# A two-block fp32 model on one core: the order of work in the norms, and half of the z projections moved among the state-space convolutions

**Profile.** How to read it: one execution, slowest core, us unless ns; L and a number is a source line. 1 busy time by engine, 2 the same in 40 slices (tenths; PEclk the granted TensorE clock), 3 DMA queues, 4 the chain that set the end, 5 groups by cost and what they waited for, 6 DMA issues and landing times.

```text
span 2663.8 us, 50233 instructions
## 1 busy us (share of the span) xinstructions
PE 2417.8 (91%) x21276; PEld 2332.5 (88%) x21276; DVE 1650.6 (62%) x2550; ACT 1278.8 (48%) x1876; POOL 315.6 (12%) x174
## 2 busy tenths in 40 slices
PE   8999898976999999999889778999897899878998
PEld 8998887866999999999778768999886899867997
DVE  6655654577676666556555676666556676656774
ACT  5446523543454454465334534444443665445663
POOL 0003211221000000023112210000000240000420
PEclk9999999998999999999999979999997999988999
DMA  6655511442456656547213423575551466522663
GB/s 211 185 182 162 178 51 54 144 143 72 156 178 190 189 183 190 183 144 212 66 48 124 141 92 123 183 216 183 157 156 33 137 196 190 149 83 64 190 186 116
DMA packets 393883, 388.93 MB, mean 146 GB/s; under 512 B 25446, under 2 KB 390972, under 8 KB 392380
## 3 DMA queue, kind: packets, MB, share of 16 engines
q1 hardware_dynamic: 390128, 371.45, 45.8%
q10 hardware_dynamic: 3532, 14.28, 1.6%
HBM read 384.46 MB, written 1.17 MB: 145 GB/s over the span
## 4 chain that ended last, share of the span: by engine, by line
PE 71%; DVE 16%; ACT 8%; issue 3%; DMA 1%; POOL 0%; ACTq 0%; SPq 0%; DVEq 0%
PE psum L698 20%; PE psum L699 20%; PE psum L700 19%; DVE w_lo L539 3%; ACT w_hi L530 3%; DVE psum L945 3%; PE psum L1220 2%; DVE ssm_w L1659 1%; ACT psum L924 1%; DVE pad L933 1%; DMA raw<-in_w_in 1%; PE psum L1226 1%; PE psum L2402 1%; PE psum L1580 1%; PE psum L1288 1%
## 5 line engine op out<-in xcount | busy, mean ns | idle before, releaser
L698 PE MATMUL psum<-x_hi,w_hi 128*128 128x256 f32 (+1 forms) x3936 | 1136.2, 289 | 67.9 <-DVE w_lo L539 31.3
L539 DVE TENSOR_TENSOR w_lo<-raw,w_hi 128x1024 fp32r<-128x1024 f32 (+1 forms) x618 | 738.4, 1203 | 604.7 <-ACT w_hi L530 602.5
L699 PE MATMUL psum<-x_lo,w_hi 128*128 128x256 f32 (+1 forms) x3936 | 1112.4, 283 | 0.0
L700 PE MATMUL psum<-x_hi,w_lo 128*128 128x256 f32 (+1 forms) x3936 | 1111.6, 282 | 0.0
L530 ACT CAST w_hi<-raw 128x1024 fp32r<-128x1024 f32 x720 | 722.9, 1025 | 333.4 <-PE psum L700 309.2
L698 PEld LDWEIGHTS psum<-x_hi,w_hi 128*128 128x128 f32 (+1 forms) x3936 | 759.5, 193 | 86.6 <-issue 38.2
L699 PEld LDWEIGHTS psum<-x_lo,w_hi 128*128 128x128 f32 (+1 forms) x3936 | 754.5, 192 | 1.9
L700 PEld LDWEIGHTS psum<-x_hi,w_lo 128*128 128x128 f32 (+1 forms) x3936 | 755.1, 192 | 0.4
L539 POOL TENSOR_TENSOR w_lo<-raw,w_hi 128x1024 fp32r<-128x1024 f32 x102 | 252.5, 2477 | 1813.6 <-ACT w_hi L530 1813.6
L698 PE MATMUL psum<-hid_hi,w_hi 128*128 128x256 f32 x1056 | 294.5, 279 | 0.8 <-DVE hid_lo L2575 0.8
L699 PE MATMUL psum<-hid_lo,w_hi 128*128 128x256 f32 x1056 | 294.3, 279 | 0.0
(11 more groups left out here) (319 smaller groups left out, 2967.0 us busy)
## 6 DMA issues: line engine op xcount, KB each, us to landing
raw<-in_w_in SPq DMA_DIRECT2D x448, 256.0 KB, 3.0
raw<-in_ffn_w_in SPq DMA_DIRECT2D x352, 256.0 KB, 3.3
raw<-in_ffn_w_out SPq DMA_DIRECT2D x176, 256.0 KB, 3.2
raw<-in_w_up SPq DMA_DIRECT2D x176, 256.0 KB, 3.2
raw<-in_w_down SPq DMA_DIRECT2D x88, 256.0 KB, 3.1
raw<-in_ssm_w_branch SPq DMA_DIRECT2D x64, 256.0 KB, 3.2
ssm_spread<-row_scratch ACTq DMA_DIRECT2D x8, 1024.0 KB, 4.8
raw<-in_dn_w_branch SPq DMA_DIRECT2D x32, 256.0 KB, 2.9
```

The source lines that it names most:

```text
L539: eng.tensor_tensor(k.lo[b % RING][:, 0:n], k.raw[b % RING][:, 0:n], k.hi[b % RING][:, 0:n].bitcast(F32), ALU.subtract).then_inc(k.lo_made ...
L698: nc.tensor.matmul(out, wh, xh, start=start, stop=False, skip_group_check=True)
L699: nc.tensor.matmul(out, wh, xl, start=False, stop=False, skip_group_check=True)
L700: return nc.tensor.matmul(out, wl, xh, start=False, stop=stop, skip_group_check=True)
```

**Starting point.**

| what | value |
|---|---|
| time, median of 3 | 2663.08 us (2659.35 to 2670.1) |
| the profiled execution, its own time and its span | 2665.07 us, 2663.8 us |
| PE busy | 2417.8 us, 91% of the span |
| DVE busy, ACT busy, POOL busy | 1650.6 us (62%), 1278.8 us (48%), 315.6 us (12%) |
| share of the chain that ended last, by engine | PE 71%, DVE 16%, ACT 8%, issue 3% |
| mean granted TensorE clock | 0.95 |

**Reference program.**

```python
def first_block(x, ...):
    h = x
    for l in range(DEPTH):                                  # DEPTH = 2
        h = h + 0.5 * swiglu(rms_norm(h, ffn1_norm[l]), ffn1_w_in[l], ffn1_w_out[l])
        u = rms_norm(h, mix_norm[l])
        (z_s, xbc, dt_s, qkv, z_d, b_d, a_d, gate_s, gate_d) = jnp.split(u @ w_in[l], split_points, axis=-1)
        y_s = mamba2_branch(z_s, xbc, dt_s, ssm_conv_w[l], ...)   # conv over xbc; z_s (2048 columns) gates
        y_d = deltanet_branch(qkv, z_d, b_d, a_d, dn_conv_w[l], ...)
        merged = (jax.nn.sigmoid(gate_s) * (y_s @ ssm_w_branch[l])
                  + jax.nn.sigmoid(gate_d) * (y_d @ dn_w_branch[l]))
        h = h + merged @ w_out[l]
        h = h + 0.5 * swiglu(rms_norm(h, ffn2_norm[l]), ffn2_w_in[l], ffn2_w_out[l])
    return rms_norm(h, final_norm)

def second_block(x, ...):
    for l in range(DEPTH):
        h = rms_norm_2(x, ln_mix_pre[l])
        x = x + rms_norm_2(hybrid_mixer(h, ...), ln_mix_post[l])
        h = rms_norm_2(x, ln_ffn_pre[l])
        x = x + rms_norm_2(conv_ffn(h, w_up[l], conv_w[l], conv_b[l], w_down[l]), ln_ffn_post[l])
    return x
```

**Modification.** Four things are altered. The sums of squares of a norm count on a semaphore line of their own (`norm_sum`), apart from the line of the low parts of x. TensorE waits for the low part of each pair of x's chunks just ahead of the first matmul that reads it, where it waited for both pairs of a block at the block's start. At the norms behind a residual block and at the final norm, ScalarE squares a pair before it copies it, VectorE adds the squares of the first three pairs alone and TensorE adds those of the last pair to the sum by two more matmuls with ones; VectorE then finishes a pair of x's chunks (multiply, add, low part) before the next but one and adds squares after all four. In the mixer of the first model, `mix_z` has 4 units of z in place of 8, with one piece at every other step of the delta rule, and the other 4 units are mixed among the 12 convolution units in `mix_b`.

```diff
--- before.py
+++ after.py
@@ -158,8 +158,9 @@
 
 
 NORM_ACT = ("hi0", "sq0", "hi1", "sq1", "hi2", "sq2", "hi3", "sq3", "ln", "rs")
-NORM_DVE = ("lo0", "lo1", "sum1", "lo2", "sum2", "lo3", "sum3", "fold")
-SUMS = ("sum1", "sum2", "sum3", "fold")
+NORM_DVE = ("lo0", "lo1", "lo2", "lo3")
+NORM_SUMS = ("sum1", "sum2", "sum3", "fold")
+SUMS = ("sum1", "sum2", "fold")
 DELTA_PE = ("sums", "turned", "kk", "qk", "ut", "mp1", "mt1", "mu1", "mp2", "mt2", "mu2", "mp3", "mt3",
             "mu3", "mp4", "mt4", "mu4", "mp5", "mu5", "wt", "un", "s0", "o0", "ws1", "s1", "o1", "ws2", "s2", "o2",
             "ws3", "o3", "osum")
@@ -208,7 +209,7 @@
         self.io_pe = line("turned_pe", ("x0", "x1", "x2", "x3", "out0", "out1"))
         self.io_dve = line("turned_dve", ("h0", "h1", "h2", "h3", "out0", "out1"))
         self.norm_act, self.norm_dve = line("norm_act", NORM_ACT), line("norm_dve", NORM_DVE)
-        self.norm_pe = line("norm_pe", ("summed",))
+        self.norm_pe, self.norm_sum = line("norm_pe", ("summed",)), line("norm_sum", NORM_SUMS)
         self.added = line("added", ("b0", "b1", "b2", "b3"))
         self.ffn_act, self.ffn_dve = line("ffn_act", ("gate", "hi")), line("ffn_dve", ("gs", "us", "mult", "lo"))
         self.conv_act, self.silu_act = line("conv_act", ("tap0", "tap1")), line("silu_act", ("out",))
@@ -246,7 +247,7 @@
             "oin_dve", ("lo0", "lo1", "lo2", "lo3"))
         self.fin_act, self.fin_dve = line("final_act", ("sq0", "sq1", "sq2", "sq3")), line(
             "final_dve", ("h0", "h1", "h2", "h3"))
-        self.post_act, self.post_pe = line("post_act", ("y0", "y1", "y2", "y3")), line(
+        self.post_act, self.post_pe = line("post_act", ("sq0", "y0", "sq1", "y1", "sq2", "y2", "sq3", "y3")), line(
             "post_pe", ("summed",))
         self.sums_act = line("sums_act", ("ln", "rs"))
         self.post_dve = line("post_dve", ("n0", "add0", "n1", "add1", "n2", "add2", "n3", "add3"))
@@ -440,9 +441,9 @@
         w = io["w_in"]
         p.run(f"mix_a{l}", [p.unit(w, l, None, ND, x, "small", (l,), k.small_dve, "raw", (COL_DT, COL_B))]
               + mixed(w, l, (COL_QKV, DCONV, "dn_cw", k.qkv), (COL_ZD, DH * DK, "silu", k.zd)))
-        p.run(f"mix_z{l}", plain(w, l, COL_Z, SI, "late", k.z))
-        p.run(f"mix_b{l}", [p.unit(w, l, COL_XBC + 256 * i, ND, x, "ssm_cw", (2 * i, k.xbc), k.silu_act, "out")
-                            for i in range(SCONV // 256)])
+        p.run(f"mix_z{l}", plain(w, l, COL_Z, SI // 2, "late", k.z))
+        p.run(f"mix_b{l}", mixed(w, l, (COL_XBC, SCONV, "ssm_cw", k.xbc),
+                                 (COL_Z + SI // 2, SI // 2, "silu", k.z[:, SI // 256:, :])))
         p.run(f"mix_c{l}", plain(w, l, COL_GS, 2 * D, "late", k.gates))
         p.run(f"branch_s{l}", branch(io["ssm_w_branch"], l, SI // P, ys, "s"))
         p.run(f"branch_d{l}", branch(io["dn_w_branch"], l, DH, yd, "d"))
@@ -723,14 +724,13 @@
         nc.tensor.wait_ge(old.line.sem, old.line.on(old.rnd, old.step))
     hi, lo = pe_weights(k, w)
     xh, xl, first, n = blk.src
-    for c in range(first, first + n):
-        if ready:
-            line, rnd, step = ready(c)
-            if w.passed.get(line, 0) < line.on(rnd, step):
-                w.passed[line] = line.on(rnd, step)
-                nc.tensor.wait_ge(line.sem, line.on(rnd, step))
     for t in range(2):
         for c in range(n):
+            if ready and t == 0:
+                line, rnd, step = ready(first + c)
+                if w.passed.get(line, 0) < line.on(rnd, step):
+                    w.passed[line] = line.on(rnd, step)
+                    nc.tensor.wait_ge(line.sem, line.on(rnd, step))
             at = c * 256 + t * P
             ins = three(nc, bank[:, t * S:t * S + S], hi[:, at:at + P], lo[:, at:at + P], xh[:, first + c, :],
                         xl[:, first + c, :], blk.start and c == 0 and t == 0, blk.stop and c == n - 1)
@@ -777,7 +777,7 @@
 
 
 def dve_pre_sum(k, n, p):
-    nc, a, d = k.nc, k.norm_act, k.norm_dve
+    nc, a, d = k.nc, k.norm_act, k.norm_sum
     if p == 0:
         return
     nc.vector.wait_ge(a.sem, a.on(n, f"sq{p}"))
@@ -794,7 +794,7 @@
 def pe_pre(k, n):
 
     def sums():
-        k.nc.tensor.wait_ge(k.norm_dve.sem, k.norm_dve.on(n, "fold"))
+        k.nc.tensor.wait_ge(k.norm_sum.sem, k.norm_sum.on(n, "fold"))
         k.nc.tensor.matmul(k.bank(6)[:, 0:S], k.ones[:, :], k.tmp[:, 0, :], start=True, stop=True).then_inc(
             k.norm_pe.sem, k.norm_pe.one(n, "summed"))
     return sums
@@ -1001,10 +1001,11 @@
 
     for b in range(*k.stage[name]):
         if k.blocks[b].stop:
-            u, n = k.units[k.blocks[b].unit], w.round("unit")
+            u = k.units[k.blocks[b].unit]
             a = flat(dst[:, u.arg[0]:u.arg[0] + 2, :])
             for _ in range(gap):
                 yield
+            n = w.round("unit")
             k.nc.scalar.wait_ge(k.unit_dve.sem, k.unit_dve.on(u.rnd, "out"))
             k.nc.scalar.activation(a, a, fn).then_inc(k.unit_act.sem, k.unit_act.one(n, "out"))
 
@@ -1019,7 +1020,7 @@
 
 
 def beside_delta(i):
-    return 1
+    return 1 - i % 2
 
 
 def beside_attention(i):
@@ -1916,23 +1917,28 @@
 
 
 def dve_sum(k, n, p, ready):
+
     nc, d = k.nc, k.sums_dve
-    if p == 0:
+    if p in (0, 3):
         return
     nc.vector.wait_ge(*ready)
     if p > 1:
         nc.vector.wait_ge(d.sem, d.on(n, f"sum{p - 1}"))
     nc.vector.tensor_tensor(k.tmp[:, 0:2, :], k.tmp[:, 0:2, :], k.tmp[:, two(p), :], ALU.add).then_inc(
         d.sem, d.one(n, f"sum{p}"))
-    if p == 3:
-        nc.vector.wait_ge(d.sem, d.on(n, "sum3"))
+    if p == 2:
+        nc.vector.wait_ge(d.sem, d.on(n, "sum2"))
         nc.vector.tensor_tensor(k.tmp[:, 0, :], k.tmp[:, 0, :], k.tmp[:, 1, :], ALU.add).then_inc(
             d.sem, d.one(n, "fold"))
 
 
 def pe_sum(k, n):
-    k.nc.tensor.wait_ge(k.sums_dve.sem, k.sums_dve.on(n, "fold"))
-    k.nc.tensor.matmul(k.bank(6)[:, 0:S], k.ones[:, :], k.tmp[:, 0, :], start=True, stop=True).then_inc(
+    nc, (line, r) = k.nc, (k.post_act, n - 1) if n else (k.fin_act, 0)
+    nc.tensor.wait_ge(k.sums_dve.sem, k.sums_dve.on(n, "fold"))
+    nc.tensor.matmul(k.bank(6)[:, 0:S], k.ones[:, :], k.tmp[:, 0, :], start=True, stop=False)
+    nc.tensor.wait_ge(line.sem, line.on(r, "sq3"))
+    nc.tensor.matmul(k.bank(6)[:, 0:S], k.ones[:, :], k.tmp[:, 6, :], start=False, stop=False)
+    nc.tensor.matmul(k.bank(6)[:, 0:S], k.ones[:, :], k.tmp[:, 7, :], start=False, stop=True).then_inc(
         k.post_pe.sem, k.post_pe.one(n, "summed"))
 
 
@@ -1970,17 +1976,13 @@
                                                  k.scale[:, 1, :], ALU.mult, ALU.mult)
         ins.then_inc(k.fin_dve.sem, k.fin_dve.one(0, f"h{p}"))
 
-    def after(p):
+    scaled(0)
+    for p in range(4):
+        if p < 3:
+            scaled(p + 1)
         dve_pre_lo(k, 3 * L, p, gain)
+    for p in range(4):
         dve_pre_sum(k, 3 * L, p)
-    scaled(0)
-    scaled(1)
-    after(0)
-    after(1)
-    scaled(2)
-    scaled(3)
-    after(2)
-    after(3)
 
 
 
@@ -2464,16 +2466,17 @@
     if p == 0:
         nc.scalar.preload_act_table_set(LN_EXP)
     nc.scalar.wait_ge(k.mm_done, u.done)
+    nc.scalar.activation(k.tmp[:, two(p), :], b, FN.Square).then_inc(a.sem, a.one(u.rnd, f"sq{p}"))
     for j in range(2):
-        nc.scalar.activation(k.y[:, 2 * p + j, :], b[:, j, :], FN.Copy, scale=gain(2 * p + j))
-    nc.scalar.activation(k.tmp[:, two(p), :], b, FN.Square).then_inc(a.sem, a.one(u.rnd, f"y{p}"))
+        ins = nc.scalar.activation(k.y[:, 2 * p + j, :], b[:, j, :], FN.Copy, scale=gain(2 * p + j))
+    ins.then_inc(a.sem, a.one(u.rnd, f"y{p}"))
     return
     yield
 
 
 def dve_y(k, u):
     p = u.arg[0]
-    dve_sum(k, 1 + u.rnd, p, (k.post_act.sem, k.post_act.on(u.rnd, f"y{p}")))
+    dve_sum(k, 1 + u.rnd, p, (k.post_act.sem, k.post_act.on(u.rnd, f"sq{p}")))
     return
     yield
 
@@ -2483,25 +2486,24 @@
     nc, d = k.nc, k.post_dve
     nc.vector.wait_ge(k.sums_act.sem, k.sums_act.on(1 + n, "rs"))
 
-    def add(p):
+    def times(p):
         by = k.scale[:, 1, :].unsqueeze(1).to_broadcast([P, 2, S])
         nc.vector.tensor_tensor(k.y[:, two(p), :], k.y[:, two(p), :], by, ALU.mult).then_inc(d.sem, d.one(n, f"n{p}"))
+
+    def add(p):
         nc.vector.wait_ge(d.sem, d.on(n, f"n{p}"))
         nc.vector.tensor_tensor(k.h[:, two(p), :], k.h[:, two(p), :], k.y[:, two(p), :], ALU.add).then_inc(
             d.sem, d.one(n, f"add{p}"))
-
-    def after(p):
+    times(0)
+    for p in range(4):
+        add(p)
+        if p < 3:
+            times(p + 1)
         if nxt:
             dve_pre_lo(k, 3 * L + n + 1, p, gain_of(k, nxt))
+    if nxt:
+        for p in range(4):
             dve_pre_sum(k, 3 * L + n + 1, p)
-    add(0)
-    add(1)
-    after(0)
-    after(1)
-    add(2)
-    add(3)
-    after(2)
-    after(3)
 
 
 def act_post(k, n, nxt):
```

**Predicted.** It took PE to bound the delta rule and a DVE and ACT loop to pace the convolutions. Mixer 16, squares 7 and low parts 1 summed to 24 us faster: 2640 us, range 2620 to 2657 us.

**Outcome.** The kernel now needs 0.79% less time.

The changed kernel takes 2643.08 us (median of 6, 2639.0 to 2647.25) against 2662.68 us before (median of 6): a ratio of 0.9921, 95% interval 0.9905 to 0.9938, so 19.6 us or 0.8% faster. Its profiled execution took 2642.92 us and has a span of 2641.4 us.

The account below looks back on a forecast made before the run.

Parts of the forecast that it names:

- The main cause: Mixer of the first model: PE holds nearly every delta-rule step, busy 146.5 of 167 us; among convolutions only 73.6 of 88.
- the mixer's term: Mixer, moving four z units to the convolution stage: 8 us a layer gained, 16 us in all.
- the norms' 8 us: Norms: 7 us from earlier sums of squares and 1 us from the waits for x's low parts.
- The delta stage: Beside the delta rule: 28.5 us a layer of pieces leave, 60% gained, 17 us; the rest becomes PE waits.
- The convolution stage: Among the state-space convolutions: receives the four z units, about 97 us against 88 us, 9 us more a layer.
- The net of the mixer: Delta stage's 17 us gain less convolution stage's 9 us growth: 8 us a layer, 16 us in all.
- the earlier sums of squares: At five norms, PE's 13.0 us of waits for folded squares: about 1.4 us less from each, 7 us.
- The waits for x's low parts: PE's 27.3 us at the norms change little: first pair sooner, second later; counted as 1 us gained.

**Why the prediction was right, and where it was not.**

The prediction was 2640 us, 23 us faster, and the kernel took 2643.08 us, 19.6 us faster (0.9905 to 0.9938 of the time before). The main cause is the one it named: TensorE's own work sets the stage of the delta rule, and half of the z projections were taken out of it and put where TensorE had idle time. With the placement of the units alone changed, the kernel was at 0.9936 (0.9913 to 0.9959), 17 us faster; with the norms' part alone it was at 1.0007 (0.9992 to 1.0023), no gain. That the sum came out so near is in part luck: the mixer's term was too small and the norms' 8 us, which their part did not bring, made up for it.

**The delta stage: right mechanism, term too small.** The prediction took 28.5 us of matmul pieces out of each layer and counted 60% of it, 17 us, on the thought that the pieces had covered the latency of ScalarE and VectorE. The stage is 21.4 and 20.4 us shorter in the two layers, about 73%; over all traces it took 155.9 to 157.9 us with the old placement (six stages) and 132.7 to 135.7 us with the new (eight), 22.6 us less in the mean, 79%. In the levels of the triangular inverse nearly nothing was covered. The chain that ended last, in order of time, of the kernel before (start us, us, what), one level:

```profile
351.92 2.01 PE psum L1220 x64
...
354.82 1.08 PE psum L1220 x32
...
356.80 2.01 PE psum L1220 x64
```

The same of the changed kernel:

```profile
347.69 2.08 PE psum L1221 x64
349.77 0.32 PE psum L699
...
350.66 1.08 PE psum L1221 x32
351.74 0.01 issue
351.75 2.08 PE psum L1221 x64
```

A level took 4.88 us (351.92 to 356.80) and takes 4.06 us (347.69 to 351.75): 0.82 us is gained of the 0.89 us that a piece of six matmuls takes, and between the 32 and the 64 matmuls, where a piece stood, the engine now waits 0.01 us. Of the 28.5 us, 7.2 us were not gained in the first layer: PE is busy for only 23.6 us less (140.82 to 117.18 us), with the stage's granted clock down from 0.95 to 0.93, and idle for 2.3 us more (15.8 to 18.1 us). So less than a tenth of the 28.5 us turned into waits, where the prediction had put 40%. Where the remaining pieces stand matters little: put at every step until they ran out, they made the stage 4.1 and 2.5 us longer, where it varies by 3 us between traces, with the granted clock down to 0.89 in the first layer's stage.

**The convolution stage: right, with the term 2 to 3 us too small.** The prediction let the stage grow by 9 us a layer for 192 matmuls more (22.5 us at 0.117 us); it grew by 11.8 and 11.3 us. Before, a convolution unit came every 6.93 us for 5.6 us of matmuls, paced by a loop through VectorE and ScalarE. Two things pay for the added units: a unit of z between convolutions adds only 3.35 us, and four SiLUs of z fewer stand behind the convolutions, each of which stretches the loop from 6.41 to 6.93 us; 4 times 3.35 less 4 times 0.52 is 11.3 us. That the mixture itself would be what pays was tried: with the z units behind the convolutions the kernel was at 0.9913 (0.9891 to 0.9934), no slower, since the stage grew by 4.2 us more and the stage behind it was 4.0 us shorter.

**The net of the mixer** was predicted at 8 us a layer, 16 us in all. In the profiled executions the two stages give 9.6 and 9.1 us, 18.7 us in all, and 17.6 us with the state-space stage behind them; over all traces the mean is 10.2 us a layer.

**The norms: this step failed.** The prediction counted 7 us for the earlier sums of squares, from five waits of 2.6 us, and 1 us for x's low parts. The first half happened: TensorE ended the sum of squares 3.6 us after the last matmul ahead of it without the change and mostly 2.1 us with it: 1.5 to 2.0 us sooner at four norms and 0.75 us at the final norm. The waits for x's low parts, which the prediction let "change little", fell by 3.6 us (27.3 to 23.7 us). The failed step is that it stopped there: it looked at the first wait behind the sum and put at nothing what VectorE's new order does to the weight blocks behind it. ScalarE and VectorE now take turns pair by pair, with 2.1 us of idle time on VectorE, and the sums of squares at the end of the order run into GpSimd's subtractions for the weights: at the norms ahead of the two convolutional FFNs one of three sums takes 2.83 us in place of 0.68, beside the fold, which takes 2.49 us in place of 0.42 in either order. VectorE's own subtraction for a weight block is then 4.3 us late against the old order, and TensorE waits for it: in the second model its waits for the weights' low parts rose from 2.0 to 10.2 us with the norms' part alone, and were 3.9 us with VectorE's old order.

With the early sums kept and VectorE's old order put back, the norms' part gave 11.6 us (ratio 0.9957, 0.9941 to 0.9974), where with the new order it gave nothing (1.0007). Between the two orders that is some 13 us; their traces have 10.3 us of it by the 240th matmul behind each norm (4.6, 2.2 and 4.2 us at the three norms between parts of the second model, 0.7 us the other way at the final norm of the first). Of the 11.6 us, some 8 us can be located (1.1 to 2.0 us at each of the five norms), in a single execution at the top of that kernel's times with a span only 5.1 us below the one before; what the rest is stays open. How the loss divides between idle time and additions that stand still is read from traces alone: at the norm with no GpSimd work beside it the new order costs 2.2 us, at the two others 4.6 and 4.2 us, so at these each has about half. The whole change with the sums put back between the pairs gave 0.9911 (0.9889 to 0.9932) against 0.9921 for the change as it is, the same.

**What to carry to other kernels.**

Filler work beside a serial chain covers latency only if the engine would wait without it; look in the chain that ended last whether the filler and the chain's own work already stand back to back, and if they do, price each piece in full and move it to a stage that another engine paces. When a change brings a wait forward, follow the two engines that fed it until they meet the next shared load, and compare the traces ten blocks later and not at the first matmul. Two changes that are timed only together can hide that one of them is worth nothing in its form and 11.6 us in another.

**What the runs showed of the hardware.**

In these traces VectorE and GpSimd stop each other for whole instructions. In the changed kernel, a VectorE addition of 128x512 fp32 that starts at 2073.43 us, 0.08 us behind a GpSimd subtraction (2073.35 us, 2.37 us long), takes 2.83 us in place of 0.68, and so ends 0.54 us behind GpSimd's end. It goes the other way too: in the kernel before, GpSimd's subtraction that begins within VectorE's takes 2.93 us, not 2.37:

```profile
2101.57 1.21 DVE L539 TENSOR_TENSOR w_lo<-raw,w_hi 128x1024 fp32r<-128x1024 f32 x1
```

```profile
2102.11 2.93 POOL L539 TENSOR_TENSOR w_lo<-raw,w_hi 128x1024 fp32r<-128x1024 f32 x1 [0.75 <-ACT w_hi L530]
```

The Trainium skill, page "SBUF — State Buffer", section "SBUF: two separate sides", says that the port pair these two engines share is an exclusive lock held for a whole instruction, and that a VectorE instruction with two SBUF inputs contends for it with a GpSimd instruction that reads SBUF. These traces agree, with the numbers above.

The granted clock, here a mean over time at its two levels of 1.2 and 2.4 GHz, differed with the same matmuls in another order: in the first layer's delta stage it was 0.93 with the z pieces at every other step and 0.89 with the same 24 pieces in the first steps, and the stage was 4.1 us longer, 2.4 us of it in the matmuls.

At a granted clock of 1.00 TensorE's dense matmuls still came at two paces. In the last FFN, whose code is the same in both, the kernel before ran 851 matmuls in 100 us (2489 to 2589 us) and the kernel with the placement alone 885 (2467.7 to 2567.7 us), with PE busy without a gap in both. From the last matmul ahead of its norm to the last one ahead of the next, that FFN took 198.4 and 193.5 us. What decides the pace stays open; between two single executions it is worth some 5 us in this FFN.
